# Hybrid decoder block on eight cores: the first steps of the prefix loop in a new order

**Profile.** How to read it: one execution, slowest core, us unless ns; L and a number is a source line. 1 busy time by engine, 2 the same in 40 slices (tenths; PEclk the granted TensorE clock), 3 DMA queues, 4 the chain that set the end, 5 groups by cost and what they waited for, 6 DMA issues and landing times.

```text
span 416.1 us, 7032 instructions; the slowest of 8 cores (412.0 to 416.1 us)
## 1 busy us (share of the span) xinstructions
PE 396.0 (95%) x2566; PEld 356.3 (86%) x2566; DVE 269.5 (65%) x527; ACT 256.5 (62%) x418; POOL 176.1 (42%) x144
## 2 busy tenths in 40 slices
PE   5899999799999999999999998999999999999993
PEld 4899978598889899988787998999999888888882
DVE  1726999868889989868366656677667422332324
ACT  2576887768988786289464557666666444334434
POOL 4775383367888888500002322332224224223323
PEclk9699999879999999999999999999999999999998
DMA  7974695344444531346934485766665675676632
GB/s 178 306 213 142 174 290 211 105 148 152 152 152 153 157 98 44 81 180 182 266 113 134 132 209 185 222 179 174 184 202 161 195 206 194 179 203 198 179 102 102
DMA packets 21206, 71.17 MB, mean 171 GB/s; under 512 B 3170, under 2 KB 3220, under 8 KB 21172
## 3 DMA queue, kind: packets, MB, share of 16 engines
q1 hardware_dynamic: 21172, 70.72, 56.5%
HBM read 69.66 MB, written 1.05 MB: 170 GB/s over the span
## 4 chain that ended last, share of the span: by engine, by line
PE 68%; DVE 15%; ACT 6%; DMA 5%; issue 3%; POOL 1%; SPq 1%; POOLq 0%; ACTq 0%; DVEq 0%
PE acc L112 21%; PE acc L114 21%; PE acc L113 21%; DVE w_lo L1028 4%; DMA w_raw<-w_units 3%; DMA xo_raw<-x_own_tr 2%; ACT w_hi L671 2%; DVE fac L1064 1%; DVE probs L1113 1%; DVE qe L1078 1%; PE acc L1753 1%; PE acc L1752 1%; ACT xn_hi L714 1%; DVE wk_lo L1245 1%; DVE ke L1098 1%
## 5 line engine op out<-in xcount | busy, mean ns | idle before, releaser
L671 ACT ACTIVATE w_hi<-w_raw 128x1024 fp32r<-128x1024 f32 x94 | 98.9, 1058 | 84.3 <-PE acc L114 70.9
L1028 DVE TENSOR_TENSOR w_lo<-w_raw,w_hi 128x1024 fp32r<-128x1024 f32 x65 | 81.8, 1263 | 77.4 <-ACT w_hi L671 77.3
L524 POOL TENSOR_TENSOR w_lo<-w_raw,w_hi 128x1024 fp32r<-128x1024 f32 x29 | 71.8, 2475 | 134.1 <-ACT w_hi L671 134.1
L112 PE MATMUL acc<-hT_hi,w_hi 128*128 128x256 f32 x240 | 68.1, 284 | 1.1 <-DVE w_lo L1028 1.1
L113 PE MATMUL acc<-hT_lo,w_hi 128*128 128x256 f32 x240 | 67.9, 283 | 0.0
L114 PE MATMUL acc<-hT_hi,w_lo 128*128 128x256 f32 x240 | 67.9, 283 | 0.0
L1016 DVE SCALAR_TENSOR_TENSOR acc<-u_sb,cw_col,acc 128x256 f32<-128x256 f32 x116 | 50.9, 480 | 0.0
L112 PE MATMUL acc<-w_hi,ff_hi 128*128 128x512 f32 x128 | 49.8, 389 | 0.0
L113 PE MATMUL acc<-w_lo,ff_hi 128*128 128x512 f32 x128 | 49.8, 389 | 0.0
L114 PE MATMUL acc<-w_hi,ff_lo 128*128 128x512 f32 x128 | 49.8, 389 | 0.0
L112 PEld LDWEIGHTS acc<-hT_hi,w_hi 128*128 128x128 f32 x240 | 46.0, 192 | 1.2 <-issue 1.2
(11 more groups left out here) (260 smaller groups left out, 891.9 us busy)
## 6 DMA issues: line engine op xcount, KB each, us to landing
w_raw<-w_units SPq DMA_DIRECT2D x94, 512.0 KB, 4.7
xt_raw<-x_tr SPq DMA_DIRECT2D x14, 512.0 KB, 3.3
xn_raw<-x_nat SPq DMA_DIRECT2D x14, 512.0 KB, 3.4
xo_raw<-x_own_tr SPq DMA_DIRECT2D x4, 288.0 KB, 7.7
kz_raw<-w_kz SPq DMA_DIRECT2D x4, 272.0 KB, 7.3
own_nat<-x_nat SPq DMA_DIRECT2D x2, 512.0 KB, 11.3
h_sb<-x_nat SPq DMA_DIRECT2D x2, 512.0 KB, 9.8
out<-hn SPq DMA_DIRECT2D x4, 256.0 KB, 2.2
```

Source lines behind the costliest of these rows:

```text
L112: nc.tensor.matmul(out, w_hi, x_hi, start=first, stop=False)
L524: nc.gpsimd.tensor_tensor(w_lo[:, slot, :], w_raw[:, slot, :], w_hi[:, slot, :].bitcast(F32), ALU.subtract).then_inc(w_lo_ok[slot], 1)
L671: nc.scalar.activation(w_hi[:, slot, :], w_raw[:, slot, :], ACT.Copy).then_inc(w_hi_ok, 1)
L1028: nc.vector.tensor_tensor(w_lo[:, slot, :], w_raw[:, slot, :], w_hi[:, slot, :].bitcast(F32), ALU.subtract).then_inc(w_lo_ok[slot], 1)
```

**Timings so far.**

| what | value |
|---|---|
| time, median of 3 | 417.32 us |
| the profiled execution | 417.8 us, span 416.1 us on the slowest core (core 3), 412.0 us on the shortest |
| TensorE, VectorE, ScalarE, GpSimd busy | 95%, 65%, 62%, 42% of the span |
| granted TensorE clock, mean over the span | 0.979 on core 3, 0.983 to 0.994 on the others |
| K product 0, core 3 | 68.60 to 71.8 us |
| scores(1, 1), core 3 | 71.82 to 72.9 us |
| K product 1, core 3 | 74.31 to 77.4 us |
| K product 2, core 3 | 81.94 to 87.5 us |
| the sigmoid with the two table loads around it, ScalarE | 60.19 to 63.95 us |

**Task.**

```python
def gla_chunked(q, k, v, log_a):
    # S_t = diag(a_t) S_{t-1} + k_t^T v_t ;  o_t = q_t S_t
    ...
    def step(state, inp):
        qi, ki, vi, bi = inp
        o_inter = jnp.einsum('bhcd,bhde->bhce', qi * jnp.exp(bi), state)
        diff = bi[:, :, :, None, :] - bi[:, :, None, :, :]
        decay = jnp.exp(jnp.where(causal[:, :, None], diff, -jnp.inf))
        scores = jnp.einsum('bhid,bhjd,bhijd->bhij', qi, ki, decay)
        o_intra = jnp.einsum('bhij,bhje->bhie', scores, vi)
        ...
# in reference():
        a_logit = jnp.einsum('bsr,rk->bsk', z, w_gate_up[l]) + b_gate[l]
        log_a = jax.nn.log_sigmoid(a_logit) / GATE_TAU
        u = c_in * jax.nn.sigmoid(c_gate)
        u = causal_depthwise_conv(u, conv_w[l], conv_b[l])
```

**Modification.** The first two steps of the prefix loop leave the loop and are written out in another order on every engine. `scores(1, 1)` moves from bank 0 to bank 1 and from before `self_scores(1)` to behind K product 1 and `suffix(0)`; its selects move behind `kd_low(0)`. `suffix(0)` waits for the exponents of both chunks instead of the selects. The transposed tiles 0 and 1 are loaded ahead of units v2 and v3, the natural ones behind them; ScalarE makes `xt_hi` 0 ahead of v2 and v3 and `xt_hi` 2 ahead of the first softplus; the factors of chunk 1 stand behind the sigmoid instead of ahead of it; GpSimd makes `xt_lo` 0 ahead of the low part of v3. The taps of step 1's quota (2 of 124) go, and step 2 has 6 instead of 11.

```diff
-B_SCORE = ((1, 6), (4, 0))
+B_SCORE = ((1, 6), (4, 1))
...
-TAPS_STEP_ONE = 2
+TAPS_STEP_TWO = 6
...
-    return n and TAPS_STEP_ONE + (n - 1) * (NTAPS - TAPS_STEP_ONE) // (NP - 1)
+    return 0 if n < 2 else TAPS_STEP_TWO + (n - 2) * (NTAPS - TAPS_STEP_TWO) // (NP - 2)
...
@@ loads @@
-            for u in range(RING + 2, first_g):
+            for u in range(RING + 2, UNIT_AT["v", 2]):
                 load_unit(u)
-            load_prefix(0)
-            load_prefix(1)
+            load_transposed(0)
+            load_transposed(1)
+            for u in range(UNIT_AT["v", 2], first_g):
+                load_unit(u)
+            load_natural(0)
+            load_natural(1)
...
@@ GpSimd @@
-            w_lows(("gate", 3), ("v", 1), ("v", 3))
+            w_lows(("gate", 3), ("v", 1))
             xt_low(0)
+            w_lows(("v", 3))
...
@@ ScalarE @@
             q_heads(0)
+            xt_high(0)
             w_high("v", 2)
             w_high("v", 3)
-            xt_high(0)
-            gla_factors(1)
             act.wait_ge(conv_ev, 2 * CT)
             nc.scalar.activation(sig[:, :, :], sig[:, :, :], ACT.Sigmoid).then_inc(sig_ok, 1)
             nc.scalar.preload_act_table_set(EXP_LN)
+            gla_factors(1)
             q_heads(1)
...
             x_square(1)
+            xt_high(2)
             z_transposed(0)
...
-            for n in range(1, NP + 1):
+            softplus(0)
+            la_high(0)
+            decays(0)
+            z_transposed(1)
+            kd_high(0)
+            xn_high(0)
+            x_square(2)
+            for n in range(2, NP + 1):
...
@@ VectorE @@
-            gla_expo(1)
             conv_evacuate(2)
             conv_evacuate(3)
+            gla_expo(1)
             w_lows(("v", 2))
             scaled_q(1)
             scaled_k(1)
             gla_select(0, 0)
             gla_select(0, 1)
-            gla_select(1, 0)
-            prefix_z(0)
             dve.wait_ge(sig_ok, 1)
             nc.vector.tensor_tensor(u_sb[:, :, :], u_sb[:, :, :], sig[:, :, :], ALU.mult).then_inc(u_ok, 1)
+            prefix_z(0)
+            gla_select(1, 0)
+            log_decay(0)
+            la_low(0)
+            prefix_z(1)
+            decayed_k(0)
+            kd_low(0)
             gla_select(1, 1)
-            for n in range(1, NP + 1):
+            for n in range(2, NP + 1):
...
@@ TensorE @@
+                if (c, part) == (1, 1):
+                    pe.wait_ge(probs_ok, SELECT_PART[0])
...
-                        pe.wait_ge(probs_ok, TT * SELECTS)
+                        pe.wait_ge(probs_ok, SELECTS + SELECT_PART[0])
                         pe.wait_ge(upd_ok, 1)
+                if n == 0 and (a, b) == (1, 1):
+                    pe.wait_ge(probs_ok, TT * SELECTS)
...
                 if n == 0:
-                    pe.wait_ge(probs_ok, TT * SELECTS)
+                    pe.wait_ge(expo_ok, TT)
                     pe.wait_ge(tri_ok, 2)
...
             scores(1, 0)
             prefix_k(0)
-            scores(1, 1)
             self_scores(1)
             prefix_zt(0)
             chunk_update()
             prefix_logits(0)
-            for n in range(1, NP + 1):
+            prefix_k(1)
+            suffix(0)
+            scores(1, 1)
+            prefix_zt(1)
+            whole_tile(0)
+            prefix_logits(1)
+            for n in range(2, NP + 1):
```

More of the change, by code:

```diff
@@ L443, in load_unit, with load_transposed @@
                 sp.dma_start(w_raw[:, u % RING, :], src).then_inc(w_ld[u % RING], 16)
-            def load_prefix(n):
+            def load_transposed(n):
                 if n >= 2:
@@ L451, in load_prefix, with load_natural @@
                 sp.dma_start(xt_raw[:, n % 2, :], x_tr[tile_of(n)]).then_inc(xt_ld[n % 2], 16)
+            def load_natural(n):
                 if n >= XN_RAW:
@@ L488, in _ @@
             for n in range(2, NP):
-                load_prefix(n)
+                load_transposed(n)
+                load_natural(n)
             for u in range(first_g + RING, first_g + 2 * RING):
@@ L1261, in _ @@
             gla_select(0, 1)
-            gla_select(1, 0)
-            prefix_z(0)
             dve.wait_ge(sig_ok, 1)
             nc.vector.tensor_tensor(u_sb[:, :, :], u_sb[:, :, :], sig[:, :, :], ALU.mult).then_inc(u_ok, 1)
+            prefix_z(0)
[5 more added lines that the diff above has]
+            kd_low(0)
             gla_select(1, 1)
-            for n in range(1, NP + 1):
+            for n in range(2, NP + 1):
                 first, last = taps_until(n - 1), taps_until(n)
                 def some_taps(more):
-                    if n >= 2:
-                        taps(min(last, first + more))
+                    taps(min(last, first + more))
                 some_taps(TAPS_FIRST)
@@ L1675, in _ @@
                     gate_out(0)
-                if n >= 2:
-                    prefix_m(n - 2, 0, 0)
+                prefix_m(n - 2, 0, 0)
                 suffix(n - 1)
-                if n >= 2:
-                    prefix_m(n - 2, 0, 1)
+                prefix_m(n - 2, 0, 1)
                 if n < NP:
                     prefix_zt(n)
-                if n >= 2:
-                    prefix_m(n - 2, 1, 0)
+                prefix_m(n - 2, 1, 0)
                 if n < NP:
                     prefix_logits(n)
-                if n >= 2:
-                    prefix_m(n - 2, 1, 1)
+                prefix_m(n - 2, 1, 1)
                 if n < NP:
```

**Forecast.** TensorE was taken to set the time; of a possible 5.4 us (waits 2.9, slow clock 2.5), 0.8 was kept at suffix(1). 417.3 - 0.8 gives 416.5 us, 414.2 to 418.6 in 8 of 10 cases.

**Outcome.** The edit cost 0.86% of the run time.

420.35 us, the median of 5 runs (420.09 to 428.93), against 417.32: a ratio of 1.0086, 95% interval 1.0072 to 1.0099. The change makes the kernel 0.86% slower. Comparisons leave out executions in which the cores of a whole die ran at a lower clock; the 428.93 is one.

The account below looks back on a forecast made before the run.

Parts of the forecast that it names:

- the old waits: TensorE's waits for the first log decay (1.52 us), small steps (0.36) and tile 2's low part (1.04): 2.9 us in all.
- the moved selects: 3.34 us of selects, now between kd_low(0) and the second log decay: suffix(1) near 87.6 us, TensorE some 2 us ahead.
- the first gate transpose 0.7 us later: Sigmoid ahead of chunk 1's factors, and its product with the input ahead of the first gate: gate transpose 0.7 us later.
- the way to the other side: New gaps bring the clock down over K product 1 or 3: 2.5 us again, about 419 us; slower by over 0.2%: 0.30.
- The base of the sum: Start of the chain up to suffix(1): near 87.6 us against 88.38 before, so 0.8 of the possible 5.4 us kept.

**Why the prediction was wrong.**

The prediction was 416.5 us, 0.8 faster; the kernel took 420.35, 3.0 slower. Main cause: two parts of the new order, each of which lets TensorE stand and the clock fall behind it. The product of sigmoid and input was put ahead of the first gate, and the loads of the transposed tiles 0 and 1, with the parts made from tile 0, ahead of two units of weights. With both undone, and the rest of the change kept, the kernel took 416.12 us, 0.9989 of the kernel before (0.9975 to 1.0002). With only the loads undone it was 1.0064, with only the gate's place undone 1.0063, so where the other is gone either cause costs about 0.75% (1.0064 or 1.0063 less 0.9989). Together they cost 0.97%, less than the sum. In the trace they overlap: on the three cores where the clock falls over a late K product 0, TensorE waits only 0.3 to 1.5 us for the first gate, not 2.1.

- **That the old waits would go** was right. The first log decay no longer waits for the selects of chunk 1, and tile 2's low part is no longer late: waits of 1.52 and 1.04 us became none and 0.44.
- **That the moved selects would make a new wait ahead of the second suffix sum** was right, and well sized: some 2 us forecast, 1.92 measured. But that wait is not the loss: it is 1.92 us also in the kernel that loses nothing. On the core on which the sum was made (core 3), this suffix sum came at 87.65 us, where the forecast said 87.6. That match is partly luck, as the gate ahead of it came 0.8 us later than forecast, and this core is one of the two whose clock did not fall.
- **"I estimate the first gate transpose 0.7 us later"** is the first step that failed. It came 1.46 us later on core 3 (74.69 us against 73.23) and 3.1 us later in the median of the cores; 0.4 and 2.2 us of that are the later start of K product 0. The product of sigmoid and input took 1.35 us in its old place. In its new place it overlaps GpSimd's low part of tile 1 and takes 2.5 us on all eight cores. On five of them TensorE waits 2.1 us for the first gate, and on three of these the clock falls there. With the product behind the gate again it takes 1.35 us and the wait is 0.4. With the product left ahead of the gate, but the factors of chunk 1 put back ahead of the sigmoid, the product goes ahead of GpSimd's low part on five cores: 1.35 us and a wait of 0.4 there, and a ratio of 1.0036 for the kernel.
- **The load order got no price at all**, and is the second step that failed: no term of the sum lets K product 0 start later. But ScalarE needs units v1 to v3 next, and waited 2.35, 0.40 and 1.21 us for them on the slowest core. There TensorE in turn waited 1.79 us for the scaled keys and 0.94 us ahead of K product 0, and its clock fell to 0.50 over that product. K product 0 started 2.2 us later in the median, and at 71.3 us on the latest core, against 68.8 before; in two other kernels with the same work ahead of it, it started 1.0 and 1.1 us later in the median, and at 70.4 and 70.7 us on the latest core. The same loads, put into the kernel before, cost 0.38% (0.17 to 0.59), and did so by the spread of the cores: the mean core got no slower, the slowest by 1.1 us.
- **The clock** was in the forecast as the way to the other side, at "about 419 us": gaps ahead of the first gate and of the second suffix sum, with falls over K product 1 or 3. That is close to what happened. Six cores of eight fell between 68 and 80 us, three of them over K product 1 and three over K product 0; three fell again behind the second suffix sum and were back at full clock by K product 3. It got too small a share of the chances.
- **The base of the sum** was off too. It took 19.8 us from the start of K product 0 to the second suffix sum, as on the slowest core (68.60 to 88.38), and took 0.8 off it. Over the eight cores this stretch took 18.0 to 20.1 us, and on four of them it was 19.2 or less, so those had less to win.

What the waits and the falls of the clock cost can be read from single cores. From K product 0 to the second suffix sum took 17.0 us where TensorE waited 0.4 us for the first gate (all cores with both causes undone), 18.6 where it waited 2.1 us and the clock held (two cores of the changed kernel), and 20.1 where it waited 2.1 us and the clock fell behind it (three). So the wait costs 1.6 us and the fall 1.5, and a fall behind the second suffix sum another 1.4 (8.2 us to the third sum, not 6.8). What stays open is how these add up to the loss of the slowest core, which is not the same core in every execution. The place of the selects was not undone alone.

**What to carry to other kernels.**

Moving an operation on VectorE changes what GpSimd runs beside it, so cost it at its length in the new place: look up what GpSimd does there, and which of the two starts first. An earlier load is a later load for whatever was queued with it; see which unit the next engine needs first. Where the slowest of several cores is the metric, read the spread over the cores of a profile along with its slowest one: a change can leave the median core level and still cost the maximum.

**What the runs showed that was not expected.**

- A VectorE product of two SBUF tensors (128x1152) takes 1.35 us alone, 2.51 us when GpSimd's subtraction (128x1024, 2.40 us) is 1.1 us under way, and 3.56 when it starts 0.04 us behind that subtraction. Started 0.5 us ahead of it, the product keeps its 1.35 us and the subtraction takes 3.08. GpSimd's small sum behind the subtraction takes 1.30 us instead of 0.2 where the product was second.
- With two loads of 512 KB issued right behind it, a load of 512 KB was used 6.5 us after its issue on the slowest core, after a wait for it; before, 4.2 us. The weight loads of that stretch landed after medians of 5.7 to 7.1 us over the eight cores, against 4.4 to 5.7.
- TensorE waited some 2 us (1.8 to 2.6) ahead of, or just behind, K product 0 on all eight cores of the changed kernel, and on six the granted clock fell behind the wait, to 0.50 (1.2 GHz). With the wait for the first gate at 0.4 us and K product 0 on time, it stayed at 1.00 from 68 to 84 us on all 16 cores of two profiles. At full clock there the rest of the new order is worth having: with both causes and the factors' place undone the kernel takes 0.9974 of the time before (0.9951 to 0.9998).
